# Three moves inside a fused two-block transformer kernel: token rows of the second expert, gated rows of the first, and one softmax copy

## The edit

In the latent attention, VectorE's copy of piece 1 of pair 0 moves from behind the second maximum of pair 1 to ahead of it. In the expert layer, the rows of the second expert (number 1) are turned between the fifth and sixth product of the first expert (ahead of product 7) instead of behind its last one, ScalarE copies them out ahead of its second activation, and VectorE makes their row sums ahead of the sum with product 4. The gated rows of the first expert are turned behind the second product of the second expert instead of ahead of its first, and copied out behind ScalarE's first copy of that expert. All later experts keep their order.

```diff
--- before.py
+++ after.py
@@ -977,6 +977,8 @@
                 dve.wait_ge(scored, p + 1)
                 step.put(nc.vector.reduce_max(st[:, 3, :], c.bank(2).rearrange("p (e n) -> p e n", e=2), AX.X))
                 for e in range(2):
+                    if e and p == 1:
+                        turned_out(0, 1)
                     if e:
                         step.put(nc.vector.reduce_max(st[:, 4, 1:2], scores(1, 0, W - CUT), AX.X))
                     step.wait()
@@ -1004,7 +1006,8 @@
             for p in range(n):
                 if p + 1 < n:
                     maxima(p + 1)
-                turned_out(p, 1)
+                if p:
+                    turned_out(p, 1)
                 if p:
                     take(p - 1)
                 if p + 1 < n:
@@ -1650,13 +1653,17 @@
             turn_x(0)
             keep_busy(c, k, 7, 5)
             for e in range(NE):
-                for m in ORDER:
+                for i, m in enumerate(ORDER):
+                    if e == 0 and i == 5:
+                        turn_x(1)
                     multiply(e, m)
-                if e + 1 < NE:
+                    if e == 1 and i == 1:
+                        turn_h(0)
+                if 1 <= e < NE - 1:
                     turn_x(e + 1)
                 if e:
                     down(e - 1)
-                turn_h(e)
+                    turn_h(e)
             down(NE - 1)
             keep_busy(c, k, 7, 9)
 
@@ -1682,21 +1689,25 @@
 
             turned(0)
             for e in range(NE):
-                if e:
+                if e > 1:
                     hidden_out(e - 1)
                 act.wait_ge(s["product"], made(e, 1))
                 if e:
                     act.wait_ge(s["combined"], added(e - 1, 1))
                 nc.scalar.activation(first, product(1), ACT.Identity).then_inc(s["first_out"], 1)
+                if e == 1:
+                    hidden_out(0)
                 act.wait_ge(s["product"], made(e, 2))
                 if e:
                     act.wait_ge(s["gated"], 2 * e - 1)
                 nc.scalar.activation(act_out[:, 0, :], product(2), ACT.Silu).then_inc(s["silu"], 1)
+                if e == 0:
+                    turned(1)
                 act.wait_ge(s["combined"], added(e, 6))
                 if e:
                     act.wait_ge(s["gated"], 2 * e)
                 nc.scalar.activation(act_out[:, 1, :], lower, ACT.Silu).then_inc(s["silu"], 1)
-                if e + 1 < NE:
+                if 1 <= e < NE - 1:
                     turned(e + 1)
             hidden_out(NE - 1)
 
@@ -1782,6 +1793,8 @@
                 add(corner, lower, product(5))
                 if e:
                     weight_sum(e + 1, 5)
+                if e == 0:
+                    row_sums(1)
                 dve.wait_ge(s["product"], made(e, 4))
                 add(lower, lower, product(4))
                 dve.wait_ge(s["silu"], 2 * e + 1)
```

## The computation

```python
def mla_attend(qn, qr, kn, kr, v):          # 8 heads, 1280 keys, blocks of 128 queries
    s = (einsum('bqhd,bkhd->bhqk', qn, kn) + einsum('bqhr,bkr->bhqk', qr, kr)) * MLA_SCALE
    p = softmax(s, axis=-1)
    return einsum('bhqk,bkhd->bqhd', p, v)

def per_sample(hs, idx_s, val_s):           # 16 experts, 128 rows each, d = 1024, f = 512
    xs = hs[idx_s]
    a = einsum('ecd,edf->ecf', xs, w_gate)
    u = einsum('ecd,edf->ecf', xs, w_up)
    y = einsum('ecf,efd->ecd', silu(a) * u, w_down) * val_s[..., None]
    return zeros_like(hs).at[idx_s.reshape(-1)].add(y.reshape(-1, d))
```

## Baseline

| what | before |
|---|---|
| median of 3 runs | 3096.52 us (3095.26 to 3100.11) |
| the profiled execution's own time | 3097.36 us |
| its span in the trace | 3095.6 us |
| TensorE busy | 3006.5 us, 97% of the span |
| VectorE, ScalarE, GpSimd busy | 55%, 27%, 27% |
| first pair of the latent attention: TensorE idle before pieces 3 and 4 | 1.75 us |
| first expert: TensorE idle before product 1 of the second | 1.98 us |
| that product 1, and a product at full clock | 3.41 us, 1.93 us |

### Its profile

The page is one execution under the profiler, slowest core; times in us unless marked ns, Lnnn a source line. Parts: engine busy times, 40 slices in busy tenths (PEclk is TensorE's granted clock), DMA queues, the critical chain, the costliest instruction groups (busy, mean ns, idle before and its releaser), DMA issues. The chain is left out here.

```text
span 3095.6 us, 44834 instructions
## 1 busy us (share of the span) xinstructions
PE 3006.5 (97%) x18190; PEld 1802.8 (58%) x18190; DVE 1716.6 (55%) x2891; ACT 844.9 (27%) x1824; POOL 839.0 (27%) x667
## 2 busy tenths in 40 slices
PE   8999999999989999999999999999999999999999
PEld 4457758886475565444455766444445666665444
DVE  3445547776487775634322636215759777765223
ACT  3226524553212211512222355111112222221001
POOL 0004501002001110032032336113608456441323
PEclk9999999999999999999999999999999999999999
DMA  7110000002188997500100130112211112218544
GB/s 307 60 76 30 2 28 2 29 2 84 62 333 332 353 361 249 205 31 28 41 30 30 42 143 8 41 41 106 91 48 68 69 54 82 82 41 305 172 124 139
DMA packets 72492, 335.32 MB, mean 108 GB/s; under 512 B 10976, under 2 KB 12512, under 8 KB 58464
## 3 DMA queue, kind: packets, MB, share of 16 engines
q1 hardware_dynamic: 67680, 315.69, 26.9%
q0 software_dynamic: 4608, 16.78, 2.2%
HBM read 284.18 MB, written 48.23 MB: 107 GB/s over the span
## 5 line engine op out<-in xcount | busy, mean ns | idle before, releaser
L3783 PE MATMUL banks<-down_ring,down_sums 128*128 128x512 f32 x440 | 189.2, 592 | 0.0
L354 PE MATMUL banks<-w_in,hT 128*128 128x512 f32 (+1 forms) x384 | 157.1, 567 | 0.4 <-PEq L174 0.4
L3483 PE MATMUL banks<-hT,ffn_raw 128*128 128x512 f32 x352 | 154.8, 593 | 2.4 <-PEq L2967 1.3
L3599 DVE SCALAR_TENSOR_TENSOR ffn_acc<-ffn_u,s_ffn_taps,ffn_acc 128x1023 f32<-128x1023 f32 x88 | 131.7, 1507 | 30.4 <-ACT ffn_acc L3536 28.8
L816 POOL TENSOR_TENSOR prob<-prob,softmax_columns 128x640 f32<-128x640 f32 (+1 forms) x64 | 75.4, 1199 | 262.6 <-DVE softmax_columns L772 262.6
L3783 PEld LDWEIGHTS banks<-down_ring,down_sums 128*128 128x128 f32 x440 | 83.7, 190 | 105.1 <-issue 103.4
L354 PEld LDWEIGHTS banks<-w_in,hT 128*128 128x128 f32 x384 | 72.0, 190 | 77.0 <-issue 77.0
L1645 PE MATMUL banks<-expert_wd,expert_hT 128*128 128x512 f32 x256 | 112.7, 593 | 1.2 <-DVE expert_y L1744 1.2
L3483 PEld LDWEIGHTS banks<-hT,ffn_raw 128*128 128x128 f32 x352 | 66.8, 190 | 78.1 <-issue 75.1
L1584 POOL DMA_INDIRECT expert_sums<-expert_y,idxT x15 | 23.8, 1584 | 290.2 <-DVE expert_y L1744 290.2
L3810 DVE TENSOR_TENSOR down_ring<-down_ring 128x512 f32<-128x512 f32 x49 | 39.6, 809 | 98.0 <-DMA down_ring<-in_w_down 97.6
(11 more groups left out here) (675 smaller groups left out, 6701.4 us busy)
## 6 DMA issues: line engine op xcount, KB each, us to landing
down_ring<-in_w_down SPq DMA_DIRECT2D x132, 256.0 KB, 2.9
expert_wg<-in_w_gate SPq DMA_DIRECT2D x16, 2048.0 KB, 7.8
expert_wu<-in_w_up SPq DMA_DIRECT2D x16, 2048.0 KB, 12.5
expert_wd<-in_w_down SPq DMA_DIRECT2D x16, 2048.0 KB, 12.0
ffn_raw<-in_w_ffn SPq DMA_DIRECT2D x22, 1024.0 KB, 6.5
wmod_slab<-in_w_mod SPq DMA_DIRECT2D x6, 2048.0 KB, 7.5
act_rows<-ffn_acc SPq DMA_DIRECT2D x22, 512.0 KB, 2.6
act_rows<-act_rows SPq DMA_DIRECT2D x22, 512.0 KB, 8.2
```

Of the source, the lines that this page charges most:

```text
L354: last = nc.tensor.matmul(c.ps[:, base + a:base + b], h[:, q, :], k.w_in[i][:, q, 0:b - a], start=q == 0, stop=q == KD - 1)
L3483: last = nc.tensor.matmul(c.bank(fi), wt[:, q, :], x[:, q, :], start=q == 0 and m != 2, stop=q == 3, skip_group_check=True)
L3599: nc.vector.scalar_tensor_tensor(acc[:, fi, g, j:SEQ], u[:, g, fi, 0:SEQ - j], k.ffn_taps[:, (f * 2 + g) * 4 + 2 - j:(f * 2 + g) * 4 + 3 - j],
L3783: return nc.tensor.matmul(c.bank(4 * (p % 2) + t), stationary_of(s)[:, P * t:P * t + P], w[s % RING][:, 0, :], start=j == 0, stop=j == N - 1)
```

## Forecast, written ahead of the run

The prediction took TensorE to bound both places, with a transfer ending its wait in the experts. It summed 3096.5 + 2.5 (experts: 1.0 + 1.5) + 0 (latent pair) = 3099.0 us, range 3095.5 to 3102.5.

## Timing with the edit

Change in run time: +0.21%.

The changed kernel takes 3103.45 us (median of 15 runs, 3098.30 to 3110.20) against 3097.21 us (15 runs, 3093.88 to 3100.14) of the kernel before: a ratio of 1.0021, with a 95% interval of 1.0014 to 1.0028, or 4.3 to 8.7 us. The profiled execution took 3100.15 us, with a span of 3098.4 us.

What follows compares the result with a forecast made beforehand.

Steps and rivals of the forecast that it cites:

- The main cause: Experts: turning the second expert's rows earlier delays the third expert's weight transfer, and with it product 4, by about 1.0 us.
- the idle would be gathered ahead of product 4: Second expert: the idle before product 1 is not removed but becomes one gap of some 4 us before product 4.
- the transfer would take as long as before: Experts: weights, VectorE's sum and product 4 all move only by the later issue, about 1.0 us, to about 933.5 us.
- the idle would cost clock behind it: Second expert: a slow stretch, clock 0.56 for 3.5 us, falls on product 4 and what follows, costing 1.5 us.
- The first pair of the latent attention: Copy ahead of the second maximum delays ScalarE's second exponential and the next score: +0.6 us, mean with the offset about 0.
- the offset against it: Latent pair: the slow stretch at the next score (1.7 us lost) more likely stays; if it goes, this place gains 1.1 us.
- the start of the sum: Whole kernel: 3096.5 us, the time for the kernel before, to which the forecast's terms were added.
- slowest case: Low clock for two stretches after the gap (3 us), latent loss 0.6 us, slow median 2 us: 3103.1 us.

## Looking back

### Why the prediction was wrong

The forecast was 3099.0 us, 2.5 us above the 3096.5 us taken for the kernel before, with a range of 3095.5 to 3102.5 us. Measured were 3103.45 us against 3097.21 us, 6.2 us more. The main cause was named ahead of the run and is shown: product 4 of the second expert waits for a transfer that is issued later, and TensorE's clock falls in that wait. From product 1 of the first expert to product 1 of the third, the stretch that holds the moves, the trace with the change is 4.02 us longer: product 4 starts 2.50 us later and takes 1.51 us more. The step that failed is the size of that delay. The forecast let product 4 start 1.0 us later, since it took the transfer to last as long as before.

**The main cause: a transfer issued later, right.** Product 4 of the second expert needs VectorE's first sum, and that sum stands behind weight sums of the third expert, whose weights are fetched only once the first expert's seven products are done. Turning the second expert's rows ahead of the sixth of those products puts the issue 13.52 us behind the first expert's product 1, where it was 12.34 us: 1.18 us, forecast at 1.0. Undoing this turning alone brought the kernel to 3097.91 us, next to 3097.27 us of the kernel before. Taking away what product 4 waits for, by putting those weight sums behind the second expert's own, brought it to 3092.01 us with every move of the change still in.

**That the idle would be gathered ahead of product 4: right, and its size wrong.** The forecast was a gap of some 4 us. It was 6.69 us: product 7, the one ahead of it, started 3.80 us earlier than before (forecast some 3 us), and product 4 2.50 us later (forecast 1.0 us).

**That the transfer would take as long as before: this step failed.** The sum let the weights, VectorE's sum and product 4 all move by the delay of the issue. But from the issue to the first use of the weights the three traces with the rows turned where they were (the kernel before, the moved copy alone, and the change with that turning undone) show 12.5 to 12.7 us, and the four with the rows turned early, where that use waits for them, show 13.4 to 14.0 us. Product 4 began 31.49 us behind the first expert's product 1 in place of 28.99 us: 2.50 us, of which the issue is 1.18 and the transfer 1.32 us. The view of the transfers from 1 us ahead of the issue, in 40 slices of 0.4 us, before and then after, shows where. The last number is the time from issue to landing of the up weights, the second of the expert's two loads:

```profile
GB/s 0 0 0 0 164 410 82 164 246 369 410 492 369 451 451 410 451 410 410 451 410 451 410 451 410 451 451 410 410 451 328 123 41 0 0 0 0 0 0 0
...
expert_wu<-in_w_up SPq DMA_DIRECT2D x1, 2048.0 KB, 12.3
```

```profile
GB/s 0 0 0 0 164 410 41 164 205 410 410 410 492 410 410 492 369 451 492 328 410 532 328 410 532 369 369 532 369 369 492 82 0 41 41 0 0 0 0 0
...
expert_wu<-in_w_up SPq DMA_DIRECT2D x1, 2048.0 KB, 13.6
```

The bulk is through at the same time behind the issue; after the change a last few packets come in two slices later, and VectorE's wait ends with the last. The Trainium skill, in "DMA: Bandwidth & Descriptors", section "Why a DMA increments its semaphore by 16 and not by 1", states that the engines that share a transfer finish independently and that only the full count means that all data has landed; the late packets at the end of the second line are in keeping with it.

This load landed 13.0 to 13.6 us behind its issue in all five traces with the rows turned early, and 12.1 to 12.3 us in the three others. A late landing is not new in itself: in the kernel before, the same load of the thirteen later experts landed after 12.2 to 12.6 us ten times and after 13.1 to 13.6 us three times. What ties it to the early turning was not isolated; the two kernels move the same bytes there.

**That the idle would cost clock behind it: right in mechanism, and in size in one trace of two.** Forecast were 1.5 us. Product 4 took 3.46 us where it takes 1.95 us at full clock: 1.51 us. In the trace with the expert moves alone, the copy of the latent pair left where it was, it took 3.68 us, the rows turned behind it were slow too, and the clock cost 2.39 us. With 26 products of the identity in the idle the granted clock stayed at 1.00, product 4 took 1.95 us, and the kernel 3099.33 us. In the Trainium skill, "TensorE: Matmul & The Clock Gate" states in its section "HAM oscillation — how this bites in real kernels" that a wait for a transfer can throttle TensorE again, so that the work behind it starts at the low clock; the clock of 0.55 in the stretch behind the 6.69 us of idle agrees.

**The first pair of the latent attention: the cost near, the offset against it wrong.** Putting the copy ahead of the second maximum was priced at 0.6 us; it cost 0.43 us (9.13 us from the start of one score to the start of the next in place of 8.70 us). I then set against it a chance that the next score, slow in the trace before, would run at full clock, and counted the place as 0. But the kernel before has such a chance as well: with the old order that score took 4.12 us in one trace and 2.43 us in another; with the new order it took 2.43 us in one and 3.98 or 4.12 us in five. No trace shows that the order moves the chance, so it sets nothing against the 0.43 us. Alone, with the experts as before, the moved copy made 3096.76 us of 3097.33 us, no difference that can be measured.

**The sum after the fact.** The two traces with the expert moves and nothing added have stretches of 43.21 and 43.81 us, the three with the rows turned where they were 39.03 to 39.19 us: a difference of means of 4.4 us. With 0.43 us of the latent attention that is 4.8 us, inside the measured 4.3 to 8.7 us. Behind the stretch, up to the end of the experts, these five traces agree within 0.02 us. The other 1.4 us up to the difference of the medians were not located.

**The range.** The terms as measured would have made 3096.5 + 4.8 = 3101.3 us, which is still inside the range. What carried the median past 3102.5 us is, besides the mis-sized delay, the start of the sum (the kernel before took 3096.52 us in three executions and 3097.21 us in fifteen) and the 1.4 us that were not located. The forecast's own slowest case came to 3103.1 us, and the range ended below it. Single executions spread far more than that: 3098.3 to 3110.2 us with the change. One source of it shows in a trace of the expert moves alone, from an execution of 3106.95 us: behind the same wait of 2.26 us in the second block the clock stood at 0.57 over 20 us, where the kernel before has 0.93, which is worth some 7 us. Whether the three executions at 3110 us lost theirs there was not seen, as they left no trace.

### What to carry to other kernels

When work moves ahead of the instruction that frees a buffer, the transfer into that buffer moves too: before counting the idle that is closed, follow the release to the engine that will use the data next, and look at what else stands in that engine's queue behind the same wait. Here the cure was in the queue's order: VectorE's sums of the next weights behind the sums that TensorE was waiting for gave 3092.0 us, where the moves without it gave 3103.5 us. A wait of a transfer is not a constant (in one trace of the kernel before the same load landed 12.2 to 13.6 us behind its issue), so a path that ends on the last packet deserves a spread of a microsecond in the sum.

### What the runs showed of the hardware that was not expected

The same order of instructions, with the same 1.74 us of wait ahead of it, was followed by a score at full clock in one trace (2.43 us) and at the low one in five others (3.98 or 4.12 us). The Trainium skill, "TensorE: Matmul & The Clock Gate", section "What's actually happening", states that the monitor's window runs freely and doesn't start with the kernel, so that the number of slow matmuls varies from run to run; that the same wait is followed by either clock here is in keeping with it.

The length of a slow stretch varies as well: behind the same wait of 2.26 us in the second block, the mean clock over 20 us was 0.93 in the kernel before and 0.57 in one execution of the expert moves alone.

The transfer of the same 4.19 MB took 12.5 to 14.0 us until its use, at over 400 GB/s for most of its course. Its second load landed either 12.2 to 12.6 or 13.1 to 13.6 us behind its issue, within one trace of the kernel before.

One product of 128 x 128 by 128 columns in float32 shows as two matmul instructions: 54 of them as 108, in 12.32 us, or 0.228 us each.
